# Three weight pieces of layer two's first expert unit issued ahead of the first gather of tokens

### What is the reference?

```python
def expert_block(args):
    tok, e = args
    gu = h[tok] @ w13[e]
    g, u = jnp.split(gu, 2, axis=-1)
    return (jax.nn.silu(g) * u) @ w2[e]
```

### What was edited?

The last three pieces of layer two's first unit move ahead. One is issued in the batch behind the last matmul of the stage after attention, which grows from three pieces to four. The other two are issued when the stage's last stores have landed, and ahead of the queue's wait for the first gather. The layer's loads through the table of experts then begin at piece 9 in place of piece 6.

```diff
@@ sp_post
         if l:
             sp.wait_ge(s_y, TA + TX)
-            sp_moe_fixed(sp, l, 3, AHEAD[l])
+            sp_moe_fixed(sp, l, 3, 7)
...
-    AHEAD, BEFORE_TABLE = [2, 6], [7, 10]
+    AHEAD, BEFORE_TABLE = [2, 9], [7, 10]
@@ sp_moe_fixed
-            assert piece < 2
-            src = e_w13[l, e].rearrange("(p k) f -> p k f", p=P)[:, 4 * piece:4 * piece + 4, :]
+            if piece < 2:
+                src = e_w13[l, e].rearrange("(p k) f -> p k f", p=P)[:, 4 * piece:4 * piece + 4, :]
+            else:
+                src = e_w2[l, e].rearrange("(p k) f -> p k f", p=P)
@@ sp_moe
         for s in s_x1st + s_h2st:
             sp.wait_ge(s, post_stored(l))
+        if l:
+            sp_moe_fixed(sp, l, 7, AHEAD[l])
         sp.wait_ge(s_xg[0], xg_count(l, 0))
```

### What did one profiled run look like?

The page is one execution under the profiler, slowest core; times in us unless marked ns, Lnnn a source line. Parts: engine busy times, 40 slices in busy tenths (PEclk is TensorE's granted clock), DMA queues, the critical chain, the costliest instruction groups (busy, mean ns, idle before and its releaser), DMA issues.

```text
span 2936.3 us, 39019 instructions
## 1 busy us (share of the span) xinstructions
PE 2734.2 (93%) x15329; PEld 1492.7 (51%) x15329; DVE 1381.8 (47%) x2565; ACT 757.5 (26%) x1692; POOL 620.6 (21%) x885
## 2 busy tenths in 40 slices
PE   5999999999998998999999989989999989988884
PEld 1444444789897554333333334458885544332332
DVE  2644442799998556111111146469995551111114
ACT  2311110577776001000000034146661010000000
POOL 1544420355555001000000026420000010000002
PEclk8999999999999999999999999989999989999997
DMA  6577760342521435999999864453334289999998
GB/s 241 162 229 245 252 168 0 75 88 55 108 55 67 177 115 211 425 381 425 400 424 390 372 237 149 136 144 59 59 59 193 80 355 383 389 427 422 419 422 341
DMA packets 209543, 685.56 MB, mean 233 GB/s; under 512 B 36534, under 2 KB 131942, under 8 KB 176336
## 3 DMA queue, kind: packets, MB, share of 16 engines
q1 hardware_dynamic: 112128, 587.26, 53.5%
q10 hardware_dynamic: 83744, 56.88, 6.3%
q0 software_dynamic: 13488, 38.93, 3.4%
HBM read 608.90 MB, written 83.96 MB: 236 GB/s over the span
## 4 chain that ended last, share of the span: by engine, by line
PE 76%; DMA 14%; DVE 6%; issue 1%; POOL 1%; ACT 1%; SPq 1%; POOLq 0%; ACTq 0%; DVEq 0%; PEldq 0%
PE psum L481 15%; PE psum L2143 14%; DMA moe_ring<-in_e_w 10%; PE psum L1559 9%; PE psum L2160 8%; PE psum L1182 5%; PE psum L1131 5%; PE psum L537 3%; PE psum L1320 3%; PE psum L1307 3%; PE psum L1136 2%; PE psum L1348 2%; PE psum L443 1%; DMA ada_w<-in_ada_w 1%; PE psum L2120 1%
## 5 line engine op out<-in xcount | busy, mean ns | idle before, releaser
L2143 PE MATMUL psum<-moe_ring,moe_xT 128*32 128x512 f32 (+2 forms) x3744 | 603.4, 609 | 44.8 <-DMA moe_ring<-in_e_w 41.2
L481 PE MATMUL psum<-qkv_w,act_hT 128*128 128x512 f32 x1120 | 501.8, 602 | 6.5 <-ACT act_hT L631 3.0
L2143 PEld LDWEIGHTS psum<-moe_ring,moe_xT 128*32 128x32 f32 (+2 forms) x3744 | 205.7, 124 | 409.8 <-issue 403.0
L481 PEld LDWEIGHTS psum<-qkv_w,act_hT 128*128 128x128 f32 x1120 | 210.0, 192 | 272.3 <-issue 270.3
L2160 PE MATMUL psum<-moe_ring,moe_hT 128*32 128x512 f32 (+2 forms) x1872 | 301.8, 604 | 12.2 <-DMA moe_ring<-in_e_w 9.9
L2235 DVE TENSOR_TENSOR moe_hh<-psum,moe_sg 128x512 f32<-128x512 f32 x42 | 29.0, 692 | 600.5 <-PE psum L2143 600.5
L1559 PE MATMUL psum<-wo,out_oT 128*128 128x512 f32 x576 | 257.5, 601 | 1.9 <-DVEq L1628 1.5
L2204 ACT ACTIVATE moe_sg<-psum 128x512 f32<-128x512 f32 x42 | 25.1, 597 | 733.0 <-PE psum L2143 733.0
L1247 DVE TENSOR_REDUCE att_nmax<-psum 128x1 f32<-128x1280 f32 x144 | 201.7, 1402 | 23.1 <-PE psum L1131 21.1
L1131 PE MATMUL psum<-att_kT,att_q 128*128 128x512 f32 (+1 forms) x832 | 192.8, 366 | 8.1 <-ACT att_prob L1199 5.0
L1199 ACT ACTIVATE att_prob<-psum,att_nmax 128x1280 f32<-128x1280 f32 (+1 forms) x160 | 184.9, 1159 | 43.7 <-DVE att_nmax L1247 40.8
(11 more groups left out here) (344 smaller groups left out, 3537.3 us busy)
## 6 DMA issues: line engine op xcount, KB each, us to landing
moe_ring<-in_e_w SPq DMA_DIRECT2D x192, 2048.0 KB, 22.9
ada_w<-in_ada_w SPq DMA_DIRECT2D x48, 1024.0 KB, 6.2
qk_d<-qkv_stg ACTq DMA_DIRECT2D x112, 256.0 KB, 2.8
att_q<-qk_d SPq DMA_DIRECT2D x32, 640.0 KB, 12.8
att_q<-qk_d SPq DMA_DIRECT2D x64, 256.0 KB, 5.2
qkv_w<-in_a_wqkv SPq DMA_DIRECT2D x6, 2048.0 KB, 10.2
att_kT<-qk_d SPq DMA_DIRECT2D x32, 320.0 KB, 5.7
prep_y<-y_d SPq DMA_DIRECT2D x10, 1024.0 KB, 7.5
```

The source lines that it names most:

```text
L481: ins = nc.tensor.matmul(psum[:, u.par, :], hT[:, k, u.t * P:(u.t + 1) * P], qw[:, u.C % 2, k], start=(k == 0), stop=(k == KD - 1))
L2143: ins = nc.tensor.matmul(psum[part, bank, :], xT[:, 4 * half + k, part], ring[:, slot_of(CHUNK[l][r, half]), k, bank * DE:(bank + 1) * DE] ...
```

### What were the times without the change?

| what | value |
|---|---|
| time, median of 3 runs | 2943.51 us (2940.17 to 2944.51) |
| span of the profiled execution | 2936.3 us |
| TensorE busy | 2734.2 us (93%) |
| mean granted TensorE clock | 0.970 |
| chain that ended last: PE, DMA | 76%, 14% |
| weight pieces (2,048 KB each), median from issue to landing | 22.9 us |
| first gather of layer two's experts | issued at 2368.85 us |

### What did the forecast say?

The path was taken to run through TensorE, which waits for the first gather. Terms of 6.0 (gather), 0.5 (store) and 0.5 us (clock) sum to 7.0, from 2943.5 to 2950.5 us, range 2945.0 to 2954.0.

### Did it help?

Change in run time: +0.25%.

The changed kernel takes 2948.47 us (median of 9 runs, 2942.71 to 2952.48), the kernel before 2940.26 us over 9 runs. The ratio is 1.0025 with a 95% interval of 1.0017 to 1.0034, so the change costs 5 to 10 us, about 7.4 by the ratio and 8.2 by the medians.

A forecast was written before the change was run, and what follows sets the result against it.

The forecast's parts named there:

- the gather would become one like its neighbours: Layer two's first gather, beside weight pieces, would take 11.2 us instead of 5.2, so TensorE gets tokens 6.0 us later.
- the store of the last tile would be held up by 0.5 us: Ahead of the first gather: the last token tile's store shares with a fourth piece, about 0.5 us.
- a lower clock would cost 0.5 us: Layer two's first unit: TensorE, idle longer, may run some first matmuls at a lower clock, 0.5 us by estimate.
- the pieces' earlier arrival buys nothing: Layer two's first unit: the pieces were in time before, as TensorE waits for tokens there; gain nothing.
- the delay goes on to the end: Behind the first unit: TensorE frees weight slots up to 2465 us, so the delay of 7.0 us reaches the end.
- The rival, that the 3.8 us of idle DMA come back in the weight-bound tail: Gather passes pieces with little loss, 3.8 us return in the tail: 2939.7 us; no own chance, over 0.2% faster 0.06.

### Why was the prediction right, and where terms were off?

The main cause is the slowed gather. Two weight pieces of 2,048 KB issued just ahead of it (and the end of a third) share the DMA engines with it, and it takes 11.6 us from issue to landing instead of 4.3; TensorE, which has nothing else to do, starts the turns of the gathered tokens (their transposes) 6.2 us later, and the kernel ends 7.4 us later by the ratio of 1.0025. With only these two pieces ahead of the gather the ratio was 1.0030; with only the remaining piece moved ahead, 1.0002.

- That the gather would become one like its neighbours, 11.2 us instead of 5.2, and so TensorE's tokens 6.0 us late: the mechanism was right, and TensorE's start, 6.1 us later behind the gather's issue, came so close partly by luck. Before, the gather took 4.3 us and not 5.2, which was read from where the weight queue and TensorE went on; it grew by 7.3 us. But before, TensorE did not wait for it: the tokens lay ready for 1.2 us until 12 filling matmuls, whose results are not used, were done, and so much of the growth did not reach TensorE. The two errors nearly cancel. With one piece ahead of it, the gather took 7.9 us, with two 11.1. While it ran in the changed kernel, the engines moved about 430 GB/s, so 430 x 11.6 = 5.0 MB, of which its 128 rows of 4 KB are a tenth. The Trainium skill ("DMA: Bandwidth & Descriptors", section "Issuing engines are not separate DMA queues") says that DMAs issued by SyncE, ScalarE and GpSimd run on the same 16 DMA engines and interleave. By that rule another queue gives the gather no free way, and the trace agrees: issued on GpSimd's queue, it took 11.6 us beside the pieces on SyncE's.
- That the store of the last tile would be held up by 0.5 us: too large, the gather was issued 0.1 us later. The store already ran beside three pieces, 12.3 us, and a fourth one behind them changes little (12.4).
- That a lower clock would cost 0.5 us: this term was mis-sized, and has two signs. The turns and the first 64 matmuls with `w13` ran 0.9 and 2.0 us longer after 6 us of idle TensorE (granted clock 0.70 from 2382 to 2393 us, half of full speed, that is 1.2 of 2.4 GHz, up to about 2388 and full speed from 2390); with 24 more filling matmuls in that gap the clock stood at 1.00, both went back, and the second unit started 2.9 us earlier. Against it, the `w2` group of the first unit (its 64 matmuls with `w2`) took 7.07 us instead of 8.77. Net 1.1 us.
- That the pieces' earlier arrival buys nothing: before, the `w2` group did not wait for its weights (its 0.78 us of idle time ended with VectorE's copy of its input). For one piece it is shown, as its early issue alone left the time unchanged within 2.1 us below and 3.2 above; for all three, no later step of the path got shorter but the `w2` group, and that by its clock. The nearly empty stretch of the DMA engines only moved behind the gather.
- That the delay goes on to the end: 7.4 us at the second unit and 7.4 us at the wait for weights 61 us later, as TensorE was busy for 59.7 of 60 us in between. The rival, that the 3.8 us of idle DMA come back in the weight-bound tail, didn't show: up to that wait the weights wait for slots that TensorE frees (the DMA share falls to 0.67, from 0.81 before), and TensorE was late.

Sum of the terms as measured: 0.1 + 6.1 + 1.1 = 7.4 us, where 7.0 was forecast. The forecast started from 2943.5 us, the median of three runs, where nine runs give 2940.3; so the forecast time lies 2.0 us above the measured 2948.5, though the change came out larger than forecast.

What stays open is the tail: in the profiles it is 3.7 us longer with the change than before (474.4 and 470.7 us from that wait to the end), and 3.6 us longer with one piece ahead of the gather, where the time rose by 6.3 us though the second unit was only 3.4 us late. The first 1.5 of the 3.7 us arise up to the next wait for weights, where TensorE is busy nearly throughout and its granted clock is 0.95 instead of 0.97. Part of the rest can be chance: the two profiled executions lie 12.2 us apart, the medians 8.2, and the runs of one kernel spread over 4 to 10 us.

### What carries over to other kernels?

A small transfer on which an engine waits should not find bulk prefetch beside it: an empty memory path just ahead of a short, needed load isn't waste. Here each piece of 2,048 KB issued just ahead of the gather made it about 3.4 us longer (4.3, 7.9 and 11.1 us with none, one and two). Ask of a prefetch moved ahead whether anybody waited for it: here nobody did. And if an engine has to wait, filling work that keeps its clock up can take back part of the delay: in the profile 2.9 of the second unit's 7.4 us here, though the times of the runs don't separate the two kernels.

### What did the hardware show that was not expected?

The `w2` group of the first unit, 64 matmuls behind the same 0.78 us wait, took 8.77 us before and with only the batch's extra piece moved ahead. It took 7.07 us in the four kernels that start the unit 2.3 us or more later than before: the whole change, two pieces or one piece ahead of the gather, and the whole change with 24 more filling matmuls. In the busy times of before (us; PE, PEld, DVE, ACT and POOL busy, with instructions; granted clock, DMA share, GB/s) the granted clock is 0.86 of full speed in that stretch, and in the changed kernel it stays at 1.00 from 2403 to 2413:

```profile
2393.00:2405.00 12.00, 10.39 (x75) 3.59 (x74) 6.38 (x12) 0.60 (x1) 0.45 (x1) 0.86 0.82 304
```

Read in steps of 2 us, the clock of before is 0.52 and 0.63 from 2394 to 2398, so for most of that time at the lower of its two levels (1.2 of 2.4 GHz), and 1.00 on either side. TensorE had been busy for 1.50 and 0.83 us of the two steps ahead. In the changed kernel it was busy for 1.75 and 0.75 us of the two steps ahead of the group, and the clock stayed up. So 1.7 us of the delay came back in the four kernels that start late; that the late start is the reason isn't shown. What TensorE did just ahead is the same in all of them (the halves, then four transposes), and the runs don't tell what decides it.
